# Reordering the local stage of a hybrid attention and long-convolution layer on 8 cores

**Profiler page.** The page is one execution under the profiler, slowest core; times in us unless marked ns, Lnnn a source line. Parts: engine busy times, 40 slices in busy tenths (PEclk is TensorE's granted clock), DMA queues, the critical chain, the costliest instruction groups (busy, mean ns, idle before and its releaser), DMA issues. The chain is left out here.

```text
span 943.2 us, 13247 instructions; the slowest of 8 cores (927.9 to 943.2 us)
## 1 busy us (share of the span) xinstructions
PE 848.0 (90%) x5036; PEld 701.5 (74%) x5036; DVE 674.6 (72%) x1002; ACT 405.4 (43%) x674; POOL 402.7 (43%) x199
## 2 busy tenths in 40 slices
PE   3677999999999999998889989888988999999994
PEld 0255777777777566666689989767877999999994
DVE  4728687898985899999599678785623599966003
ACT  3536655556461423221153211355234655766332
POOL 2416402104020058787224311341334488987981
PEclk9958999999999999999999999999999999999997
DMA  7953112030102533315345987531722355555541
GB/s 209 315 177 90 44 47 78 23 101 33 58 30 71 204 117 98 96 47 152 136 174 172 273 239 224 179 121 44 273 73 106 114 183 174 180 184 187 187 156 45
DMA packets 53767, 127.67 MB, mean 135 GB/s; under 512 B 6185, under 2 KB 11953, under 8 KB 53704
## 3 DMA queue, kind: packets, MB, share of 16 engines
q1 hardware_dynamic: 44786, 105.21, 35.2%
q10 hardware_dynamic: 8918, 21.62, 7.3%
HBM read 119.00 MB, written 5.77 MB: 132 GB/s over the span
## 5 line engine op out<-in xcount | busy, mean ns | idle before, releaser
L1270 POOL TENSOR_TENSOR ring_w_lo<-ring_w_raw,ring_w_hi 128x1024 fp32r<-128x1024 f32 x74 | 180.9, 2459 | 82.6 <-ACT ring_w_hi L1265 81.5
L323 POOL TENSOR_TENSOR front_xsum<-front_xsum,front_sq 128x512 f32<-128x512 f32 (+1 forms) x35 | 47.0, 1343 | 176.9 <-ACT front_sq L510 173.0
L133 PE MATMUL front_bank<-front_act_hi,front_w_hi 128*128 128x512 f32 x256 | 111.9, 437 | 6.7 <-DVE front_act_lo L694 6.7
L1265 ACT ACTIVATE ring_w_hi<-ring_w_raw 128x1024 fp32r<-128x1024 f32 x74 | 77.9, 1055 | 61.2 <-DMA ring_w_raw<-in_w_down 31.6
L135 PE MATMUL front_bank<-front_act_hi,front_w_lo 128*128 128x512 f32 x256 | 102.4, 400 | 0.0
L133 PE MATMUL up_acc<-ffn_hi,ring_w_hi 128*128 128x258 f32 x352 | 100.3, 285 | 2.1 <-POOL ring_w_lo L1270 2.1
L134 PE MATMUL front_bank<-front_act_lo,front_w_hi 128*128 128x512 f32 x256 | 102.0, 398 | 0.0
L134 PE MATMUL up_acc<-ffn_lo,ring_w_hi 128*128 128x258 f32 x352 | 99.8, 283 | 0.0
L135 PE MATMUL up_acc<-ffn_hi,ring_w_lo 128*128 128x258 f32 x352 | 99.5, 283 | 0.0
L1027 PE MATMUL hy_own<-hy_x_own,hy_w_own 128*128 128x260 f32 x320 | 73.4, 383 | 4.6 <-DMA hy_w_own<-in_w_in 4.6
L1027 PEld LDWEIGHTS hy_own<-hy_x_own,hy_w_own 128*128 128x128 f32 x320 | 60.6, 190 | 21.3 <-issue 7.2
(11 more groups left out here) (353 smaller groups left out, 2214.8 us busy)
## 6 DMA issues: line engine op xcount, KB each, us to landing
ring_w_raw<-in_w_up SPq DMA_DIRECT2D x44, 512.0 KB, 3.6
loc_wm_and_sum<-in_w_mod SPq DMA_DIRECT2D x64, 256.0 KB, 4.3
ring_w_raw<-in_w_down SPq DMA_DIRECT2D x22, 512.0 KB, 3.4
hy_w_own<-in_w_in ACTq DMA_DIRECT2D x18, 512.0 KB, 3.5
front_wm<-in_w_mod SPq DMA_DIRECT2D x8, 1024.0 KB, 17.3
x_group<-in_x SPq DMA_DIRECT2D x24, 256.0 KB, 3.5
front_w_raw<-in_w_in SPq DMA_DIRECT2D x8, 512.0 KB, 15.8
loc_w_raw<-in_w_in ACTq DMA_DIRECT2D x8, 512.0 KB, 4.5
```

Source lines behind the costliest of these rows:

```text
L133: nc.tensor.matmul(out, w_hi, x_hi, start=first, stop=False)
L323: nc.gpsimd.tensor_tensor(out, out, sq[:, k % 2, 0:width(g)], ALU.add).then_inc(x_used, 1)
L1265: self.nc.scalar.activation(self.hi[:, slot, :, :], self.raw[:, slot, :, :] if there is None else there, ACT.Copy).then_inc(self.hi_done, 1)
L1270: self.nc.gpsimd.tensor_tensor(self.lo[:, slot, :, :], self.raw[:, slot, :, :] if there is None else there, self.hi[:, slot, :, :].bitcast ...
```

**Timings so far.**

| | us |
|---|---|
| median of three runs (963.25, 948.73, 944.75) | 948.73 |
| the profiled execution, its own time | 945.0 |
| span of its slowest core, which the profile shows | 943.2 |
| spans of the other seven cores | 927.9 to 941.3 |
| local stage on TensorE, from its first product to the last reduction | 473.2 to 598.9 |
| VectorE idle before the first `y_hy` sum of the spectral stage (at 464.31) | 8.56 |
| the four `x0_conv` calls in the local stage, on VectorE | 492.6 to 505.8 |
| median from issue to landing of a weight tile of the local stage (512 KB) | 4.5 |
| median from issue to landing of a piece of the modulation matrix (256 KB) | 4.3 |

**Task.**

```python
def reference(x, c, ctx, c_ctx, w_mod, b_mod, ...):
    sh_mix, sc_mix, g_mix, sh_ffn, sc_ffn, g_ffn = adaln(c, w_mod, b_mod, N_MOD)   # silu(c) @ w_mod + b_mod
    ctx_mod = adaln(c_ctx[None, :], w_mod[:, :2 * D_MODEL], b_mod[:2 * D_MODEL], 2)
    hc = modulate(rmsnorm(ctx, norm_mix_pre), ctx_mod[0], ctx_mod[1])
    k_c, v_c = jnp.split(hc @ w_in[:, D_ATTN:3 * D_ATTN] + b_in[D_ATTN:3 * D_ATTN], 2, axis=-1)
    h = modulate(rmsnorm(x, norm_mix_pre), sh_mix, sc_mix)
    q, k, v, hy, gl = split_proj(h @ w_in + b_in)
    y_na = neighbourhood_attention(axial_rope(q), axial_rope(k), v, q, k_c, v_c, na_rpb)
    y_hy = hyena_branch(hy, ...)              # x0, x1, v = split(dwconv(hy)); x0 * long_conv(x1 * v)
    x = x + g_mix * rmsnorm(merge_branches(y_na, y_hy, gl, w_o_na, w_o_hy, w_out), norm_mix_post)
    h = modulate(rmsnorm(x, norm_ffn_pre), sh_ffn, sc_ffn)
    return x + g_ffn * rmsnorm(conv_ffn(h, ...), norm_ffn_post)
```

**Modification.** The three-tap convolution of the first gate (`x0_conv`) moves from the local stage to the end of the spectral stage, and `y_hy` is multiplied by it at the start of VectorE's work behind the token scaling. The query partners are fetched after job 12 and not after job 8. The last key rotation stands before piece 28 and not 30, the query rotation stays before piece 40. ScalarE splits the weight tile whose slot comes free with the current job one job earlier when the next job is a key job. The modulation sums get a third buffer, the pieces a sixth, and the reductions stand after jobs 4, 6, 8, 11, 14, 17, 20 and 23 (before: 9, 11, 13, 15, 17, 19, 21, 23).

```diff
@@ spectral stage, VectorE
+            def x0_conv(n):
+                at = lambda name: vec[:, VEC[name] + 2 * KH + n:VEC[name] + 2 * KH + n + 1]
+                x, o = core.x0_proj[:, n, :], core.x0[:, n, :]
+                nc.vector.tensor_scalar(x[:, 0:2], x[:, 0:2], core.corec[:, EDGE:EDGE + 1], None, ALU.mult)
+                nc.vector.tensor_scalar(x[:, NQ - 2:NQ], x[:, NQ - 2:NQ], core.corec[:, EDGE + 1:EDGE + 2], None, ALU.mult).then_inc(x0_step, 1)
+                dve.wait_ge(x0_step, 3 * n + 1)
+                nc.vector.tensor_scalar(o, x[:, 1:LOCAL + 1], at("hy_w1"), at("hy_b"), ALU.mult, ALU.add).then_inc(x0_step, 1)
+                dve.wait_ge(x0_step, 3 * n + 2)
+                nc.vector.scalar_tensor_tensor(o, x[:, 0:LOCAL], at("hy_w0"), o, ALU.mult, ALU.add).then_inc(x0_step, 1)
+                dve.wait_ge(x0_step, 3 * n + 3)
+                nc.vector.scalar_tensor_tensor(o, x[:, 2:LOCAL + 2], at("hy_w2"), o, ALU.mult, ALU.add).then_inc(x0_done, 1)
+
+            dve.wait_ge(own_out, KH)
+            for n in range(KH):
+                x0_conv(n)
             for q in range(KH):
                 dve.wait_ge(scaled, q + 1)
                 dve.wait_ge(inv_mm, q + 1)
@@ local stage
-    WM = 5
+    WM, SUMS = 6, 3
...
-        FIRST_SUM, ROTATE_AT = 2 * KH, (0, 4, 16, 30)
-        sums_at = {FIRST_SUM + (len(jobs) - FIRST_SUM) * (g + 1) // GROUPS - 1: g for g in range(GROUPS)}
+        ROTATE_AT, Q_ROTATE_AT, PARTNERS_AT = (0, 4, 16, 28), 40, 2 * KH + 4
+        sums_at = {job: g for g, job in enumerate((4, 6, *range(8, len(jobs), 3)))}
@@ local stage, TensorE
-                    last = nc.tensor.matmul(ms[:, 0, PER * g + n:PER * g + n + 1], mod_sum[:, g % 2, ds(P * n, P)], ones[:, :], start=True, stop=True)
+                    last = nc.tensor.matmul(ms[:, 0, PER * g + n:PER * g + n + 1], mod_sum[:, g % SUMS, ds(P * n, P)], ones[:, :], start=True, stop=True)
@@ local stage, ScalarE
-                if j == 2 * KH:
-                    act.wait_ge(evac, j)
+                if j == PARTNERS_AT:
+                    act.wait_ge(evac, 2 * KH)
                     act.wait_ge(rotated, KH)
                     partners(q_partner, q, qp_in)
...
-                while split < len(order) and last_job[split - ring.slots] < j:
+                long_next = j + 1 < len(jobs) and jobs[j + 1][0] == "k"
+                while split < len(order) and last_job[split - ring.slots] < j + long_next:
                     ring.split_hi(act, split)
                     split += 1
@@ local stage, VectorE
-                    if g >= 2:
-                        dve.wait_ge(mod_mm, g - 1)
+                    if g >= SUMS:
+                        dve.wait_ge(mod_mm, g - SUMS + 1)
...
-            for n in range(KH):
-                x0_conv(n)
+            tt(core.y_hy[:, :, :], core.y_hy[:, :, :], core.x0[:, :, :], ALU.mult)
             for n in range(PIECES):
                 if n in ROTATE_AT:
                     rotate(ROTATE_AT.index(n))
-                if n == PIECES // 2 + KD:
+                if n == Q_ROTATE_AT:
...
                 weigh(n)
-            dve.wait_ge(x0_done, KH)
-            tt(core.y_hy[:, :, :], core.y_hy[:, :, :], x0[:, :, :], ALU.mult)
```

More of the change, by code:

```diff
@@ L922, in hyena_phase @@
         own_step, diag_own_done, diag_loc_done = sem("own_step"), sem("diag_own_done"), sem("diag_loc_done")
+        x0_step, x0_done = sem("x0_step"), sem("x0_done")
         own_in, cols, spread, own_scaled, own_done, own_mm, own_out = (
@@ L1200, in _ @@
             dve.wait_ge(y_done, KH)
+            dve.wait_ge(x0_done, KH)
             dve.wait_ge(diag_loc_done, 1)
@@ L1291, in local_phase @@
         rs_ctx = sb("rs_ctx", [P, CTX])
-        wm_and_sum, ones = sb("wm_and_sum", [P, WM + 2, BANK]), sb("ones", [P, 1])
+        wm_and_sum, ones = sb("wm_and_sum", [P, WM + SUMS, BANK]), sb("ones", [P, 1])
         wm, mod_sum = wm_and_sum[:, 0:WM, :], wm_and_sum[:, WM:, :]
-        x0 = sb("x0", [P, KH, LOCAL])
         q_rot = core.raw["q_rot"]
@@ L1317, in local_phase @@
             sem(n) for n in ("cols", "spread", "rs_copied", "scaled", "act_hi_done", "act_lo_done"))
-        q_biased, evac, rot_step, rotated, x0_step, x0_done = (
-            sem(n) for n in ("q_biased", "evac", "rot_step", "rotated", "x0_step", "x0_done"))
+        q_biased, evac, rot_step, rotated = (sem(n) for n in ("q_biased", "evac", "rot_step", "rotated"))
         columns = [("k", 0), ("k", 1), ("q", 0), ("q", 1), ("k", 2), ("q", 2), ("k", 3), ("q", 3)]
@@ L1574, in weigh @@
                 g, kk = divmod(n, KD)
-                out = mod_sum[:, g % 2, :]
+                out = mod_sum[:, g % SUMS, :]
                 dve.wait_ge(wm_in[n % WM], 16 * (n // WM) + 16)
                 if kk == 0:
-                    if g >= 2:
-                        dve.wait_ge(mod_mm, g - 1)
+                    if g >= SUMS:
+                        dve.wait_ge(mod_mm, g - SUMS + 1)
                     nc.vector.tensor_scalar(out, wm[:, n % WM, :], core.cond[:, kk, 0:1], None, ALU.mult).then_inc(mod_step, 1)
@@ L2393, in views @@
                     return [sb(t, *tensor) for tensor in tensors]
-            core.raw["kv"], = views(("kv", [P, KH * WIN + KEY_TILES * D_ATTN]))
+            core.raw["kv"], core.x0 = views(("kv", [P, KH * WIN + KEY_TILES * D_ATTN]), ("x0", [P, KH, LOCAL]))
             core.x1, core.ffn_hi, core.ffn_lo, core.rs_mix, core.col = views(
```

**Predicted.** TensorE was taken to set the pace in the local stage; 9.0 us removed less 6.0 us for a new stand and its clock gave 3 us gained, against 948.73 us (945.0 profiled): 944.5 us, range 937 to 952.

**Effect.** The kernel now needs 1.5% more time.

The changed kernel took 962.23 us (median of 4 runs, 961.57 to 975.33); the kernel before took 947.25 us in the 4 runs it is compared with. The ratio of after to before is 1.0146, 95% interval 1.0091 to 1.0201: slower by 14 us (0.0146 of 947), the wrong way. Ratios in this document leave out executions in which one die ran at a disturbed clock, so they need not be the quotient of two medians.

The account below looks back on a forecast made before the run.

Parts of the forecast that it names:

- 9.0 us removed: Local stage, TensorE: later query partners remove 6.5 us, earlier weight splits most of 2.9 us, 9.0 us in all.
- the stand behind the query partners and its clock: Local stage: TensorE waits 4.3 us for ScalarE, held behind the query partners, then loses about 2.2 us at clock 0.63.
- most of 2.9 for the weight splits: Local stage: TensorE waits twice for a weight split, 2.9 us together; earlier splits were to remove most of it.
- The moved convolution costs nothing: End of spectral stage: the convolution needs some 7 us of VectorE and fits the 8.56 us that VectorE idles there.
- VectorE can't use the time set free: Local stage: VectorE's first piece stands behind the first key rotation, which was to start near 506, as before (505.82).
- A new stand before the first reduction, 4.5 us, and 1.5 us at a lower clock behind it: Local stage, after job 4: TensorE waits for the first group of sums, say 4.5 us, then about 1.5 us more.
- Sum: 9.0 - 6.0 = 3 us gained: Whole kernel: 9.0 us removed less 6.0 us for the new stand and its lower clock, 3 us gained.
- counter-case of 951 us: Local stage: sums for jobs 6, 8 and 11 also late by some 2 us each, with clock drops; 6 us more go.

**Why the prediction was wrong.**

The forecast was 944.5 us, a small gain; the time was 962.2, 14 us more than before and above the range.

The main cause, shown: the reductions of the modulation sums (four matmuls each, on TensorE) were placed behind jobs 4, 6, 8, 11 and so on. At the first, the third, the fourth and the sixth of these places VectorE had not finished the group. TensorE runs in program order, so it stood there, 18.0 us in all on the slowest core. With only these places put back the kernel took 944.8 us, ratio 0.9966, and the loss was gone. With them alone moved in the old kernel it lost 5 us (949.9). The other 9 or so need a second part, the query partners fetched behind job 12: with both moved in the old kernel it lost 13 us (964.4), and with the partners alone taken back in the changed kernel 4 us were left (953.9). Late partners do no harm with the old places: the 944.8 us were measured with the partners at job 12.

The steps:

- **9.0 us removed**, of which 6.5 us for the stand behind the query partners and its clock, and most of 2.9 for the weight splits. The stands did go (none and 0.3 us are left on the slowest core). But the gain was over-sized: with the reductions in their old places the change is worth 3 us. TensorE then meets the reductions sooner and stands there for 5.1 us in place of 1.4 on the slowest core. And the old stand of 4.3 us also went when only the reductions were moved, so the partners' new place was not needed for that. The earlier splits were worth nothing that could be measured: with them alone put back the changed kernel took 962.6 us.
- **The moved convolution costs nothing**: right. It ran from 452.6 to 459.7 us and VectorE was idle for another 6.3 us before the first `y_hy` sum.
- **VectorE can't use the time set free**: right, and the mechanism too. The first rotation started at 509.3; taking off that this core's stage began 1.7 us later, that is 507.6, where 506 was said. The partners' last issue ended at 505.2 and the rotation began when they had landed, so they flew 4 us and not 2. The Trainium skill (TensorE: Matmul & The Clock Gate, "Architectural detail: the array is 16× 32×32, not 1× 128×128") says that VectorE's queue is strictly first in, first out; the trace agrees, as no piece ran in the 13.7 us for which VectorE stood before the rotation, though the first six had landed by 485.5.
- **A new stand before the first reduction, 4.5 us, and 1.5 us at a lower clock behind it**: mis-sized. The stand was 8.6 us and the clock took 2.4 behind it, 11.0 for 6.0. The estimate took the old end of the group against the old end of job 4 (6.5 us apart) and then subtracted for fewer collisions with GpSimd. They did not get fewer: from the start of the first rotation to the end of the group it was 17.5 us before and 18.0 after. And the rotation came 1.7 us later, counted from the start of the stage, where job 4 did not.
- **Sum: 9.0 - 6.0 = 3 us gained**: here the forecast failed. It stopped at the first late reduction. The next three were left to a counter-case of 951 us, in which those behind jobs 6, 8 and 11 are late by 2 us each. Measured on the slowest core was no stand behind job 6, 4.7 us behind job 8, 0.5 behind job 11, and 4.2 behind job 17, which even the counter-case did not have; 3.2 and 1.8 us of clock came with the two long ones. What was left out is a loop. The stand delays job 5, job 5 delays the partners of the third key tile (issued at 533.8), VectorE waits 8.8 us for them, the third group is late, job 12 is late, and the query partners behind it hold VectorE for 6.9 us. The query partners' new place was booked only as a gain. The traces show a second cost of it: ScalarE, no longer held at job 8, makes its last weight split sooner, and GpSimd's part of that split collides with the fourth group, which takes 13.8 us in place of 9.6 (mean of the cores). That collision was not tested by itself.

(3 us off the median before, 948.73, is 945.7; the forecast lies between that and 3 us off the profiled execution, 942.0. This choice does not matter beside a miss of 18 us.)

So a late group was seen for one reduction of eight, its price was set too low by nearly half, and how one stand makes the next was not seen.

**What to carry to other kernels.**

When a reduction, a load or a rotation is moved in an in-order stream, compare for each of its places, not only the first, when the engine comes to it and when its input is complete; if the input itself waits for jobs of the same engine, a stand feeds the next one, and two moves that are harmless or cheap alone (with the partners later and the reductions in their old places 3 us faster than before, with only the reductions moved 5 us slower) can cost 13 to 14 us together. A stand of TensorE should be priced with the low clock behind it: here 1.8 to 3.2 us on top of stands of 4.2 to 8.6. Postponing the first late item is no cure where a later one is late too: with the first two reductions behind jobs 6 and 7, the stand of 8.6 us behind job 4 became one of some 10 us behind job 8. And ask what an engine does with the time when a wait is taken from it: here an earlier weight split met VectorE's pieces.

**What the runs showed of the hardware.**

- The granted clock behind TensorE's stands: 0.61 over 6.4 us after a stand of 8.6 us, 0.53 over 7.0 after 4.7 and 0.70 over 5.6 after 4.2; 2.4, 3.2 and 1.8 us were lost by it. In these three the loss didn't grow with the length of the stand.
- VectorE's weighing of seven pieces took 9.93 us at 546.6 and 5.88 at 570.2 in the changed kernel. In the first stretch GpSimd ran two weight splits (below); one such piece alone took up to 2.70 us in the kernel before, where the median was 0.75. The Trainium skill (GPSIMD Engine Reference, "Specifications") lists GpSimd's SBUF interfaces as shared with VectorE, with contention for VectorE instructions that have two SBUF inputs. The weighing has two, and the trace agrees. GpSimd in the changed kernel, 544 to 557 us:

```profile
546.18 2.51 POOL L1288 TENSOR_TENSOR loc_w_lo<-loc_w_raw,loc_w_hi 128x1024 fp32r<-128x1024 f32 x1 [5.32 <-ACT loc_w_hi L1283]
552.75 2.34 POOL L1288 TENSOR_TENSOR loc_w_lo<-loc_w_raw,loc_w_hi 128x1024 fp32r<-128x1024 f32 x1 [4.05 <-ACT loc_w_hi L1283]
```

- Small transfers were slow in a full stretch: the third key tile's partners (92 KB each) had their last issue end at 536.6, and VectorE could start on them at 543.3, in a stretch with a DMA share of 0.93.
